# Expert selection of a hybrid decoder trunk: last row tile in halves, comparisons for two row tiles, one-hots signalled singly

## The chip, the core and the metric

The kernel runs on one core of one Trainium2 chip. The metric is the device time of one execution in microseconds (us); the time before is the median of three runs.

## The reference

Two decoder layers over 512 positions of width 1024, all in float32. Each layer has a token mixer (a short gated convolution in layer 0, dilated attention in layer 1) and then a mixture of experts with a two-level choice:

```python
coarse_prob = softmax(t @ w_coarse + b_coarse)            # 4 groups
p_top, g_top = top_k(coarse_prob, 1)
fine_logits = (t @ w_fine + b_fine)[g_top]                # 4 experts of that group
f_val, f_idx = top_k(fine_logits, 2)
gate = p_top * softmax(f_val)
out = sum over the two experts of gate * ((silu(t @ w_gate[e]) * (t @ w_up[e])) @ w_down[e])
```

The result is added to the rows, and after the last layer the rows are normalised (RMSNorm) once more.

## The kernel before

The 512 rows lie as four row tiles of 128 in `h`. Float32 products are made of three products of rounded parts: every operand is split into a rounded part (`_hi`, written by ScalarE) and the rest (`_lo`, written by VectorE), and `product` (L333 to L338) issues hi*hi, hi*lo and lo*hi on TensorE. Each engine runs its own instruction list in the order written, and waits on semaphores; nothing is reordered. SP issues the loads and stores, POOL the gathers and scatters of rows.

The change lies between the mixer's output projection and the experts, once per layer:

- **Rows summed and turned.** `project` (TensorE, L1708) makes the projection; `out_rows` (VectorE, L1085) adds it to `h`, tile by tile. `turn_row` (L1700) transposes a tile in eight pieces of 128 columns into two PSUM banks. ScalarE rounds it from there (`turn_hi`, L771) and VectorE writes the rest (`turn_lo`, L1119). Each is one instruction of 1024 elements in a row for a tile. The tile 3 is summed last; its `turn_row` stands in `router` after the logits of tile 0.
- **Rows normalised and stored.** ScalarE squares and sums a tile (`square`, L764; its order is in `router_rows`, L782), POOL makes `rstd` from it and, for tiles 2 and 3, multiplies by the norm's gain (L717 to L726); ScalarE scales those two tiles (L797), VectorE makes tiles 0 and 1 (`norm_row`). SP stores each to `hn_rows` in DRAM (`store_rows`, L521). After that ScalarE clears `x_rows` (L801) and rounds the first three weight pieces (L810).
- **Logits.** `router` (TensorE, L1737): `logits(r)` does sixteen products for a row tile, eight with the hi part of the rows and eight with the lo part, giving 40 rows (20 logits, in two parts of the weights) by 128. VectorE copies them to SBUF (`logits_copy`, L1147), TensorE turns and folds them to 128 x 20 (`turn_logits`, L1750), VectorE scales them with `rstd` and adds the bias (`logits_scale`, L1152). The order on TensorE is logits 0, turn_row 3, logits 1, logits 2, turn 0, turn 1, logits 3, turn 2, turn 3.
- **Choice.** `route` (VectorE, L1159): every logit is compared with the other three of its group: differences (L1173), comparison (L1175), count (L1178), each one instruction for all four tiles, 320 elements in a row. From the counts come `oh_g`, `used` and `e12` (one-hots of the group and of the two experts).
- **The first expert's rows.** TensorE counts how many rows use each expert (L1770 to L1779). VectorE makes the one-hot columns of the first expert's rows (`first_oh`, four instructions, one semaphore signal after the last, L1197), TensorE multiplies them with the row numbers (L1783), VectorE writes the result to `tok_col` (L1210). Between the one-hots and `tok_col` VectorE does `slot_base`, `e12`, `cand_f` and `slot_i` (L1203 to L1208) for the lists of the later experts.
- **Gather.** `moe_rows` (POOL, L649) waits until `y_rows` and `x_rows` are cleared, all rows are stored, and `tok_col` is written, and then gathers the first expert's rows (L657). Once they are in, SP goes on with the weights (`later_weights`, L444), and TensorE turns the rows (`turn_x`) and starts on the first expert (`first_unit`, L1859).

```python
                pool.wait_ge(x_zeroed, l + 1)
                for stored in hn_stored:
                    pool.wait_ge(stored, 32 * (l + 1))
                pool.wait_ge(first_ready, 3 * l + 3)
```

After that a loop over experts runs at TensorE's pace, and at its end the rows are put together for the next layer or the output.

Of the kernel before, what the change touches and what calls it, by code (L numbers as in the profile page):

```python
# [31 lines left out]
P = 128  # L32
# [27 lines left out]
def build(nc, x, positions, norm_mix, norm_ffn, norm_final, conv_w_in, conv_w, conv_w_out, attn_w_qkv,  # L60
# [19 lines left out]
    with ExitStack() as ctx:  # L80
# [159 lines left out]
        beats = at("beats", [P, NT * 5, 4, 4], F, FG + 12 * KB)  # L240
# [135 lines left out]
        def normed(uc, rev):  # L376

            return rev * 6 + uc < U_OUT or U_QKV <= rev * 6 + uc < U_O

# [22 lines left out]
        def _(sp):  # L402
# [152 lines left out]
            sp.wait_ge(x_lo, 20)  # L555
# [18 lines left out]
        def _(pool):  # L574
# [74 lines left out]
            def moe_rows(l):  # L649
# [6 lines left out]
                pool.wait_ge(first_ready, 3 * l + 3)  # L656
# [84 lines left out]
        def _(act):  # L741
# [29 lines left out]
            def turn_hi(stage, r):  # L771
                act.wait_ge(x_turned, 4 * min(stage, 3) + 4 + r + 1)
                act.activation(xT_hi_all[:, :, r * P:(r + 1) * P],
                               ps[:, 2 * r:2 * r + 2, :].rearrange("p a (k n) -> p (a k) n", n=P), ACT.Copy
                               ).then_inc(x_hi, 1)

# [5 lines left out]
            def router_rows(l, stage):  # L782

                first = 8 * l + 4
                square(0, first, h_ready, 8 * l + 1)
                square(1, first, h_ready, 8 * l + 2)
                turn_hi(stage, 0)
                turn_hi(stage, 1)
                square(2, first, h_ready, 8 * l + 3)
                turn_hi(stage, 2)  # L790
                square(3, first, h_ready, 8 * l + 4)
                turn_hi(stage, 3)
                for r in range(2, NT):
                    act.wait_ge(row_gained, 2 * l + r - 1)
                    act.wait_ge(rstd_ready, first + r + 1)
                    act.wait_ge(hn_stored[r % 2], 32 * l + 16)
                    act.activation(hn[r % 2][:, :].rearrange("p (k q) -> p q k", k=KD),  # L797
                                   gained[r % 2][:, :].rearrange("p (q k) -> p q k", k=KD), ACT.Copy,
                                   scale=rstd[:, r:r + 1]).then_inc(row_scaled, 1)
                act.wait_ge(logits_turned, 4 * l + 4)  # L800
                act.activation(x_rows[:, :].rearrange("p (k n) -> p k n", k=KD),  # L801
                               iota_f[:, :].unsqueeze(1).to_broadcast([P, KD, P]), ACT.Copy, scale=0.0
                               ).then_inc(x_zeroed, 1)
# [236 lines left out]
        def _(dve):  # L1040
# [78 lines left out]
            def turn_lo(stage, r):  # L1119
                dve.wait_ge(x_hi, 4 * stage + 4 + r + 1)  # L1120
                sl = slice(r * P, (r + 1) * P)
                dve.tensor_tensor(xT_lo_all[:, :, sl],
                                  ps[:, 2 * r:2 * r + 2, :].rearrange("p a (k n) -> p (a k) n", n=P),
                                  xT_hi_all[:, :, sl].bitcast(F), ALU.subtract).then_inc(x_lo, 1)

# [33 lines left out]
            def route(l, stage):  # L1159
                logits_copy(l, 0)  # L1160
                logits_copy(l, 1)
                turn_lo(stage, 3)
                logits_copy(l, 2)
                logits_scale(l, 0)
                logits_scale(l, 1)
                logits_copy(l, 3)
                logits_scale(l, 2)
                after(logits_scale(l, 3))

                fours = lg[:, :, :].rearrange("p r (g e) -> p (r g) e", e=4)  # L1170
                fine = lg[:, :, NG:20].rearrange("p r (g e) -> p r g e", g=NG)
                places = place[:, :, :, :].rearrange("p r g e -> p (r g) e")
                after(dve.tensor_tensor(beats[:, :, :, :], fours.unsqueeze(2).to_broadcast([P, NT * 5, 4, 4]),  # L1173
                                        bc(fours, 4), ALU.subtract))
                after(dve.tensor_tensor(beats[:, :, :, :].rearrange("p n i j -> p n (i j)"),  # L1175
                                        beats[:, :, :, :].rearrange("p n i j -> p n (i j)"),
                                        tie[:, :].unsqueeze(1).to_broadcast([P, NT * 5, 16]), ALU.is_ge))
                after(dve.tensor_reduce(places, beats[:, :, :, :], AX.X, ALU.add))  # L1178
# [18 lines left out]
                for r in range(NT):  # L1197
                    ins = dve.tensor_scalar(first_oh[:, r, :], iota_f[:, :], first_pos[:, r:r + 1],
                                            used[:, r, 0:1].bitcast(F), ALU.is_equal, ALU.mult)
                ins.then_inc(first_ready, 1)  # L1200
# [8 lines left out]
                dve.wait_ge(first_ready, 3 * l + 2)  # L1209
# [405 lines left out]
            def heads_lo(j):  # L1615

                dve.wait_ge(x_hi, 16 + j + 1)
                dve.tensor_tensor(xT_lo_all[:, 2 * j:2 * j + 2, :].rearrange("p a n -> p (a n)"), out_blocks(j),
                                  xT_hi_all[:, 2 * j:2 * j + 2, :].rearrange("p a n -> p (a n)").bitcast(F),
                                  ALU.subtract).then_inc(x_lo, 1)  # L1620
# [78 lines left out]
        def _(pe):  # L1699
            def turn_row(summed, r):  # L1700

                pe.wait_ge(h_ready, summed + r + 1)
                for k in range(KD):
                    ins = pe.transpose(ps[:, 2 * r + k // 4, (k % 4) * P:(k % 4 + 1) * P], h[:, r, k::KD],  # L1704
                                       ident[:, :])
                ins.then_inc(x_turned, 1)
# [30 lines left out]
            def router(l):  # L1737
# [3 lines left out]
                def logits(r):  # L1741

                    for n, (xt, ready) in enumerate(((xT_hi_all, x_hi), (xT_lo_all, x_lo))):
                        pe.wait_ge(ready, 8 + 12 * l + r + 1)
                        for k in range(KD):
                            ins = pe.matmul(ps[0:40, logits_bank(r), 0:P], wr2[:, k, :], xt[:, k, r * P:(r + 1) * P],
                                            start=(k == 0 and n == 0), stop=(k == KD - 1 and n == 1))
                    ins.then_inc(logits_done, 1)
# [7 lines left out]
                pe.wait_ge(x_lo, 8 + 12 * l + 1)  # L1756
                logits(0)
                turn_row(8 * l, 3)
                pe.wait_ge(x_lo, 8 + 12 * l + 2)
                logits(1)  # L1760
                pe.wait_ge(x_lo, 8 + 12 * l + 3)
                logits(2)
                turn_logits(0)
                turn_logits(1)
                logits(3)
# [15 lines left out]
                pe.wait_ge(first_ready, 3 * l + 1)  # L1781
                for r in range(NT):
                    ins = pe.matmul(ps[:, 4, 0:2], first_oh[:, r, :], first_id[:, r, :], start=(r == 0),  # L1783
                                    stop=(r == NT - 1))
# [357 lines left out]
            def first_chunk():  # L2142

                for r, kh in ((0, 0), (0, 1), (1, 0), (1, 1), (2, 0), (3, 0), (2, 1), (3, 1)):
                    if r == 0:
                        pe.wait_ge(split_lo, RAW + U_QKV + kh + 1)
                    if kh == 0:
                        pe.wait_ge(x_lo, 12 + r + 1)
# [13 lines left out]
            def turn_trig():  # L2162

                pe.wait_ge(x_lo, 16)
# [49 lines left out]
            project(U_O, 1, xT_hi_all, xT_lo_all, x_lo, (18, 20), ((0, 0), (1, 0), (0, 1), (1, 1)), spread_last)  # L2214
# [23 lines left out]
```

## Time and profile before

| what | us |
|---|---|
| median of three runs | 1371.28 |
| lowest and highest of them | 1370.9 and 1371.29 |
| the profiled execution's own time | 1370.24 |
| its span, first to last instruction | 1368.5 |
| TensorE busy | 1336.5 (98% of the span) |
| VectorE busy | 1106.4 (81%) |
| ScalarE busy | 772.6 (56%) |
| POOL busy | 211.3 (15%) |

The time of an execution is longer than its span by what lies before the first and after the last instruction, 1.7 us. A busy TensorE isn't one at its peak, as its products overlap. The chain that ended last, followed back from the last instruction, tells which work set the end; rows of the timeline give start and duration of each instruction, and in brackets the idle time before it with what ended it.

### The profile page before, as it was taken

The page shows a single profiled execution, that of the slowest core. Times are in us where ns is not written, and L with a number is a line of the kernel's source. Part 1 is how long each engine was busy: PE and PEld are TensorE (multiplying, and loading weights), DVE is VectorE, ACT ScalarE, POOL GpSimd, SP SyncE. Part 2 cuts the span into 40 slices and gives each one's busy share as a digit, 9 for nine tenths or more (in the row PEclk, how much of TensorE's full clock was granted, in tenths as well). Part 3 has the DMA queues.
Part 4 walks back from the last instruction along what each step waited for, and adds up shares of the span by engine and source line. Part 5 has one row for each costly group of instructions (what it writes and reads, how often), then busy time and mean ns, then how long its engine had stood idle before and what let it go on. Part 6 is the DMA issues. An engine that isn't in the chain of part 4 may idle for free.

```text
span 1368.5 us, 20232 instructions
## 1 busy us (share of the span) xinstructions
PE 1336.5 (98%) x6987; PEld 1100.8 (80%) x6987; DVE 1106.4 (81%) x1441; ACT 772.6 (56%) x962; POOL 211.3 (15%) x313
## 2 busy tenths in 40 slices
PE   9999989999999999999999999999998999999996
PEld 7888877888888878888888778888877888888884
DVE  6756369999999997994978778687866999999998
ACT  5232256888888855223358252324925688888883
POOL 4000021111111300321200111111002111111131
PEclk9999998999999999999999999999998999999999
DMA  6338437999999965232201232330045899999994
GB/s 217 122 111 338 154 123 279 375 387 390 393 392 384 383 260 172 73 123 93 93 1 62 85 102 94 97 117 1 4 175 217 299 387 377 397 387 387 391 373 185
DMA packets 85668, 307.91 MB, mean 225 GB/s; under 512 B 12073, under 2 KB 12105, under 8 KB 69220
## 3 DMA queue, kind: packets, MB, share of 16 engines
q1 hardware_dynamic: 76624, 291.19, 57.0%
q0 software_dynamic: 8640, 15.86, 3.1%
q8 instruction: 38, 0.62, 0.2%
q14 instruction: 26, 0.21, 0.0%
q10 hardware_dynamic: 340, 0.02, 0.0%
HBM read 291.19 MB, written 31.46 MB: 236 GB/s over the span
## 4 chain that ended last, share of the span: by engine, by line
PE 90%; DVE 6%; issue 2%; DMA 1%; ACT 1%; SPq 0%; DVEq 0%; POOLq 0%; POOL 0%; ACTq 0%
PE ps L336 26%; PE ps L338 26%; PE ps L337 26%; PE ps L2116 2%; PE ps L2098 2%; PE ps L1812 2%; PE ps L2080 1%; PE ps L2083 1%; DVE W_lo L1065 1%; DVE rope_b L1649 1%; PE ps L1704 1%; DVE h L1354 1%; DMA x_rows<-hn_rows,tok_col 1%; PE ps L1829 1%; PE ps L1846 1%
## 5 line engine op out<-in xcount | busy, mean ns | idle before, releaser
L1274 DVE TENSOR_TENSOR W_lo<-m_raw,W_hi 128x2048 fp32r<-128x2048 f32 x192 | 436.0, 2291 | 45.5 <-ACT W_hi L810 42.3
L336 PE MATMUL ps<-W_hi,xT_hi_all 128*128 128x512 f32 x1016 | 403.8, 397 | 0.9 <-DVE xT_lo_all L1299 0.9
L338 PE MATMUL ps<-W_hi,xT_lo_all 128*128 128x512 f32 x1016 | 397.1, 391 | 0.0
L337 PE MATMUL ps<-W_lo,xT_hi_all 128*128 128x512 f32 x1016 | 395.4, 389 | 0.0
L810 ACT ACTIVATE W_hi<-m_raw 128x2048 fp32r<-128x2048 f32 x192 | 367.2, 1914 | 34.5 <-PE ps L338 33.5
L756 ACT ACTIVATE W_hi<-raw,mix_gain 128x512 fp32r<-128x512 f32 x192 | 123.2, 713 | 292.1 <-issue 282.6
L336 PEld LDWEIGHTS ps<-W_hi,xT_hi_all 128*128 128x128 f32 x1016 | 190.5, 188 | 44.6 <-issue 2.2
L338 PEld LDWEIGHTS ps<-W_hi,xT_lo_all 128*128 128x128 f32 x1016 | 190.7, 188 | 41.7
L337 PEld LDWEIGHTS ps<-W_lo,xT_hi_all 128*128 128x128 f32 x1016 | 190.9, 188 | 36.5
L336 PE MATMUL ps<-xT_hi_all,W_hi 128*128 128x512 f32 x560 | 219.5, 392 | 0.5 <-DVE c_gate L1472 0.4
L338 PE MATMUL ps<-xT_hi_all,W_lo 128*128 128x512 f32 x560 | 218.0, 389 | 0.0
L337 PE MATMUL ps<-xT_lo_all,W_hi 128*128 128x512 f32 x560 | 218.0, 389 | 0.0
L1065 DVE SCALAR_TENSOR_TENSOR W_lo<-raw,mix_gain,W_hi 128x512 fp32r<-128x512 f32 x192 | 144.4, 813 | 89.2 <-ACT W_hi L756 88.8
L1649 DVE TENSOR_TENSOR rope_b<-ps,turned_trig 32x512 f32<-32x512 f32 x192 | 131.9, 687 | 2.6
L336 PEld LDWEIGHTS ps<-xT_hi_all,W_hi 128*128 128x128 f32 x560 | 105.1, 188 | 26.0 <-issue 2.2
L338 PEld LDWEIGHTS ps<-xT_hi_all,W_lo 128*128 128x128 f32 x560 | 105.1, 188 | 22.1
L337 PEld LDWEIGHTS ps<-xT_lo_all,W_hi 128*128 128x128 f32 x560 | 105.1, 188 | 21.4
L715 POOL TENSOR_TENSOR qkT<-rope_a,rope_b 128x512 f32<-128x512 f32 x48 | 67.1, 1397 | 348.1 <-DVE rope_b L1649 348.1
L586 POOL TENSOR_SCALAR msq<-ssq 128x1 f32<-128x1 f32 x20 | 5.1, 254 | 341.5 <-ACT square_out L768 341.5
L827 ACT ACTIVATE xT_hi_all<-ps 128x1024 fp32r<-128x1024 f32 x30 | 30.8, 1028 | 40.8 <-PE ps L1812 40.8
L678 POOL COPY dest_col<-dest_list 128x1 int32 x28 | 18.2, 649 | 179.9 <-ACT y_rows_sb L848 179.9
L1577 DVE COPY probT<-ps 128x512 f32<-128x512 f32 (+1 forms) x48 | 30.6, 664 | 18.0 <-PE ps L2098 18.0
(280 smaller groups left out, 1378.5 us busy)
## 6 DMA issues: line engine op xcount, KB each, us to landing
m_raw<-in_w_gate_dram SPq DMA_DIRECT2D x64, 1024.0 KB, 7.6
m_raw<-in_w_up_dram SPq DMA_DIRECT2D x64, 1024.0 KB, 9.1
m_raw<-in_w_down_dram SPq DMA_DIRECT2D x64, 1024.0 KB, 8.2
raw<-in_attn_w_qkv_dram SPq DMA_DIRECT2D x36, 1024.0 KB, 5.1
raw<-in_conv_w_in_dram SPq DMA_DIRECT2D x11, 1024.0 KB, 5.3
y_rows<-zero_rows SPq DMA_DIRECT2D x2, 4096.0 KB, 17.7
y_pick<-y_rows SPq DMA_DIRECT2D x16, 512.0 KB, 7.1
raw<-in_conv_w_out_dram SPq DMA_DIRECT2D x4, 1024.0 KB, 7.5
```

What stands on the lines that cost most here:

```text
L336: pe.matmul(o, a_hi, b_hi, start=first, stop=False)
L337: pe.matmul(o, a_hi, b_lo, start=False, stop=False)
L338: return pe.matmul(o, a_lo, b_hi, start=False, stop=last)
L715: pool.tensor_tensor(o, i0, i1, ALU.add).then_inc(qkT_ready, 1)
L756: ins = act.activation(W_hi[uc % SPLIT][:, k, :], raw[uc % RAW][:, k, :], ACT.Copy, scale=norm_weight(uc, rev, k))
L810: act.activation(MW_hi[c % MSPLIT][:, :, :], m_raw[c % MRAW][:, :, :], ACT.Copy).then_inc(s["hi"], 1)
L827: act.activation(xT_hi_all[:, at:at + 2, :].rearrange("p a n -> p (a n)"), ps[:, 2:4, :].rearrange("p a n -> p (a n)"), ACT.Copy).then_inc ...
L1065: ins = dve.scalar_tensor_tensor(out=W_lo[uc % SPLIT][:, k, :], in0=raw[uc % RAW][:, k, :], scalar=norm_weight(uc, rev, k), in1=W_hi[uc % ...
L1274: dve.tensor_tensor(MW_lo[c % MSPLIT][:, :, :], m_raw[c % MRAW][:, :, :], MW_hi[c % MSPLIT][:, :, :].bitcast(F), ALU.subtract).then_inc(s[ ...
L1577: dve.tensor_copy(probT[u % TURNED][:, hd, k0:S], ps[:, bank, k0:S]).then_inc(pt_ready, 1)
L1649: ins = dve.tensor_tensor(rope_b[b % 2][dst:dst + 32, :], ps[src:src + 32, b, :], turned_trig[src:src + 32, 1, :], ALU.mult)
L1812: ins = pe.transpose(ps_r[:, 2 + k // 4, (k % 4) * P:(k % 4 + 1) * P], x_rows_r[:, k * P:(k + 1) * P], ident_r[:, :])
```

## The change

- **Tile 3 in halves.** `turn_row` for tile 3 signals after four of its eight transposes and again at the end. ScalarE rounds the two halves one by one (`last_turn_hi`), ahead of `square(3)` instead of behind it; VectorE writes the rests one by one (`last_turn_lo`), right after the first logits' copy and ahead of the second. `logits(3)` waits for the halves one by one.
- **Logits of tile 3.** Its products with the hi part are placed between the turns of logits 0 and 1, those with the lo part after the turn of logits 1.
- **Comparisons.** Differences, comparison and count become two sets of three, for the tiles 0 and 1 and for 2 and 3, 160 elements in a row. The first set stands after the scaling of tile 1; the copy of logits 3 stands between its comparison and its count. The buffer `beats` moves from a place shared with `square_out` to one of the raw weight buffers, another one in each layer, with a wait for the last reader of it.
- **One-hots.** Each `first_oh` signals by itself, and TensorE's product for a tile waits for its own.
- The counts that other waits use are adapted (one more signal for each turned tile 3, three more for the one-hots).

```diff
 lg = temp("lg", [P, NT, 20])
-beats = at("beats", [P, NT * 5, 4, 4], F, FG + 12 * KB)
+beats_of = [at(f"beats{l}", [P, NT * 5, 4, 4], F, DR + 8 * KB * l) for l in range(2)]
 place = temp("place", [P, NT, 5, 4])
...
     return rev * 6 + uc < U_OUT or U_QKV <= rev * 6 + uc < U_O
+def tile_count(stage, r):
+    return 4 * stage + 4 + r + 1 + (stage > 1)
 def logits_bank(r):
...
             pool.wait_ge(stored, 32 * (l + 1))
-        pool.wait_ge(first_ready, 3 * l + 3)
+        pool.wait_ge(first_ready, 6 * l + 6)
         pool.indirect_dma_start(x_rows[:, :], None, hn_dram,
...
     def turn_hi(stage, r):
-        act.wait_ge(x_turned, 4 * min(stage, 3) + 4 + r + 1)
+        act.wait_ge(x_turned, tile_count(min(stage, 3), r))
         act.activation(xT_hi_all[:, :, r * P:(r + 1) * P],
                        ps[:, 2 * r:2 * r + 2, :].rearrange("p a (k n) -> p (a k) n", n=P), ACT.Copy
                        ).then_inc(x_hi, 1)
+    def last_turn_hi(stage):
+        for kh in range(2):
+            act.wait_ge(x_turned, tile_count(min(stage, 3), NT - 1) + kh)
+            act.activation(xT_hi_all[:, 4 * kh:4 * kh + 4, (NT - 1) * P:],
+                           ps[:, 6 + kh, :].rearrange("p (k n) -> p k n", n=P), ACT.Copy).then_inc(x_hi, 1)
     def half_rows_hi(kh, r):
...
         turn_hi(stage, 2)
+        last_turn_hi(stage)
         square(3, first, h_ready, 8 * l + 4)
-        turn_hi(stage, 3)
         for r in range(2, NT):
...
     def turn_lo(stage, r):
-        dve.wait_ge(x_hi, 4 * stage + 4 + r + 1)
+        dve.wait_ge(x_hi, tile_count(stage, r))
         sl = slice(r * P, (r + 1) * P)
         dve.tensor_tensor(xT_lo_all[:, :, sl],
                           ps[:, 2 * r:2 * r + 2, :].rearrange("p a (k n) -> p (a k) n", n=P),
                           xT_hi_all[:, :, sl].bitcast(F), ALU.subtract).then_inc(x_lo, 1)
+    def last_turn_lo(stage, kh):
+        dve.wait_ge(x_hi, tile_count(stage, NT - 1) + kh)
+        ks, cols = slice(4 * kh, 4 * kh + 4), slice((NT - 1) * P, S)
+        dve.tensor_tensor(xT_lo_all[:, ks, cols], ps[:, 6 + kh, :].rearrange("p (k n) -> p k n", n=P),
+                          xT_hi_all[:, ks, cols].bitcast(F), ALU.subtract).then_inc(x_lo, 1)
     def half_rows_lo(kh, r):
...
     def route(l, stage):
+        beats = beats_of[l]
+        dve.wait_ge(split_lo, RAW + (U_QKV if l == 0 else U_END))
+        def differences(t):
+            fours = lg[:, 2 * t:2 * t + 2, :].rearrange("p r (g e) -> p (r g) e", e=4)
+            after(dve.tensor_tensor(beats[:, 10 * t:10 * t + 10], fours.unsqueeze(2).to_broadcast([P, 10, 4, 4]),
+                                    bc(fours, 4), ALU.subtract))
+        def comparisons(t):
+            pairs = beats[:, 10 * t:10 * t + 10].rearrange("p n i j -> p n (i j)")
+            after(dve.tensor_tensor(pairs, pairs, tie[:, :].unsqueeze(1).to_broadcast([P, 10, 16]), ALU.is_ge))
+        def places(t):
+            return dve.tensor_reduce(place[:, 2 * t:2 * t + 2, :, :].rearrange("p r g e -> p (r g) e"),
+                                     beats[:, 10 * t:10 * t + 10], AX.X, ALU.add)
         logits_copy(l, 0)
+        last_turn_lo(stage, 0)
+        last_turn_lo(stage, 1)
         logits_copy(l, 1)
-        turn_lo(stage, 3)
         logits_copy(l, 2)
         logits_scale(l, 0)
-        logits_scale(l, 1)
+        after(logits_scale(l, 1))
+        differences(0)
+        comparisons(0)
         logits_copy(l, 3)
+        places(0)
         logits_scale(l, 2)
         after(logits_scale(l, 3))
-        fours = lg[:, :, :].rearrange("p r (g e) -> p (r g) e", e=4)
-        fine = lg[:, :, NG:20].rearrange("p r (g e) -> p r g e", g=NG)
-        places = place[:, :, :, :].rearrange("p r g e -> p (r g) e")
-        after(dve.tensor_tensor(beats[:, :, :, :], fours.unsqueeze(2).to_broadcast([P, NT * 5, 4, 4]),
-                                bc(fours, 4), ALU.subtract))
-        after(dve.tensor_tensor(beats[:, :, :, :].rearrange("p n i j -> p n (i j)"),
-                                beats[:, :, :, :].rearrange("p n i j -> p n (i j)"),
-                                tie[:, :].unsqueeze(1).to_broadcast([P, NT * 5, 16]), ALU.is_ge))
-        after(dve.tensor_reduce(places, beats[:, :, :, :], AX.X, ALU.add))
+        differences(1)
+        comparisons(1)
+        after(places(1))
         after(dve.tensor_scalar(oh_g[:, :, :], place[:, :, 0, :], 0.0, None, ALU.is_equal))
...
         for r in range(NT):
-            ins = dve.tensor_scalar(first_oh[:, r, :], iota_f[:, :], first_pos[:, r:r + 1],
-                                    used[:, r, 0:1].bitcast(F), ALU.is_equal, ALU.mult)
-        ins.then_inc(first_ready, 1)
+            dve.tensor_scalar(first_oh[:, r, :], iota_f[:, :], first_pos[:, r:r + 1],
+                              used[:, r, 0:1].bitcast(F), ALU.is_equal, ALU.mult).then_inc(first_ready, 1)
         dve.wait_ge(pos_done, l + 1)
...
         slot = dve.tensor_copy(slot_i[:, :, :], cand_f[:, :, :])
-        dve.wait_ge(first_ready, 3 * l + 2)
+        dve.wait_ge(first_ready, 6 * l + 5)
         dve.tensor_scalar(tok_col[:, :], ps[:, 4, 0:1], float(2 * S), None, ALU.add).then_inc(first_ready, 1)
...
 def _(pe):
-    def turn_row(summed, r):
+    def turn_row(summed, r, halves=False):
         pe.wait_ge(h_ready, summed + r + 1)
         for k in range(KD):
             ins = pe.transpose(ps[:, 2 * r + k // 4, (k % 4) * P:(k % 4 + 1) * P], h[:, r, k::KD],
                                ident[:, :])
+            if halves and k == 3:
+                ins.then_inc(x_turned, 1)
         ins.then_inc(x_turned, 1)
...
         pe.wait_ge(wr_ready, l + 1)
-        def logits(r):
-            for n, (xt, ready) in enumerate(((xT_hi_all, x_hi), (xT_lo_all, x_lo))):
-                pe.wait_ge(ready, 8 + 12 * l + r + 1)
+        def logits(r, parts=(0, 1)):
+            for n in parts:
+                xt, ready = ((xT_hi_all, x_hi), (xT_lo_all, x_lo))[n]
+                pe.wait_ge(ready if r == NT - 1 else x_lo, 8 + 13 * l + r + 1)
                 for k in range(KD):
+                    if r == NT - 1 and k == 4:
+                        pe.wait_ge(ready, 8 + 13 * l + r + 2)
                     ins = pe.matmul(ps[0:40, logits_bank(r), 0:P], wr2[:, k, :], xt[:, k, r * P:(r + 1) * P],
                                     start=(k == 0 and n == 0), stop=(k == KD - 1 and n == 1))
-            ins.then_inc(logits_done, 1)
+            if n == 1:
+                ins.then_inc(logits_done, 1)
         def turn_logits(r):
...
                       ).then_inc(logits_turned, 1)
-        pe.wait_ge(x_lo, 8 + 12 * l + 1)
         logits(0)
-        turn_row(8 * l, 3)
-        pe.wait_ge(x_lo, 8 + 12 * l + 2)
+        turn_row(8 * l, 3, True)
         logits(1)
-        pe.wait_ge(x_lo, 8 + 12 * l + 3)
         logits(2)
         turn_logits(0)
+        logits(3, (0,))
         turn_logits(1)
-        logits(3)
+        logits(3, (1,))
         turn_logits(2)
...
                   start=True, stop=True).then_inc(pos_done, 1)
-        pe.wait_ge(first_ready, 3 * l + 1)
         for r in range(NT):
+            pe.wait_ge(first_ready, 6 * l + r + 1)
             ins = pe.matmul(ps[:, 4, 0:2], first_oh[:, r, :], first_id[:, r, :], start=(r == 0),
```

## Rows read from the trace of the kernel before

**Rows 1.** The page: the span, and the chain that ended last, by engine.

```profile
span 1368.5 us, 20232 instructions
...
PE 90%; DVE 6%; issue 2%; DMA 1%; ACT 1%; SPq 0%; DVEq 0%; POOLq 0%; POOL 0%; ACTq 0%
```

**Rows 2.** The chain in order of time, selections and first products: start us, us, what.

```profile
196.04 0.41 PE ps L1753 x2
...
203.58 4.67 DMA x_rows<-hn_rows,tok_col
...
209.83 2.05 PE ps L1864 x4
...
213.58 1.09 PE ps L1870 x4
...
1066.02 1.50 PE ps L1870 x4
```

**Rows 3.** Timeline of TensorE, layer 0: start us, us, engine, line, operation, out<-in, count.

```profile
193.96 0.62 PE L1753 MATMUL ps<-fold,lgT 40*128 40x20 f32 x4
194.51 0.68 PE L1746 MATMUL ps<-xT_hi_all,wr 128*40 128x128 f32 x8
195.03 0.64 PE L1746 MATMUL ps<-xT_lo_all,wr 128*40 128x128 f32 x8
...
201.35 1.02 PE L1783 MATMUL ps<-first_id,first_oh 128*128 128x2 f32 x4 [1.73 <-DVE first_oh L1198]
...
208.30 1.25 PE L1812 MATMUL ps<-ident_r,x_rows_r 128*128 128x128 f32 x8 [0.91 <-DMA x_rows<-hn_rows,tok_col]
```

**Rows 4.** Timeline of VectorE, layer 0, from the last rounding to `tok_col`.

```profile
193.32 1.21 DVE L1122 TENSOR_TENSOR xT_lo_all<-ps,xT_hi_all 128x1024 fp32r<-128x1024 f32 x1
...
195.70 0.28 DVE L1150 COPY lgT<-ps 40x128 f32<-40x128 f32 x1 [0.69 <-PE ps L1746]
...
196.54 0.24 DVE L1156 SCALAR_TENSOR_TENSOR lg<-ps,rstd,bias_r 128x20 f32<-128x20 f32 x1 [0.21 <-PE ps L1753]
196.82 0.49 DVE L1173 TENSOR_TENSOR beats<-lg 128x320 f32<-128x320 f32 x1
...
198.39 0.17 DVE L1179 TENSOR_SCALAR oh_g<-place 128x16 f32<-128x16 f32 x1
...
200.19 1.12 DVE L1198 TENSOR_SCALAR first_oh<-iota_f,first_pos,used 128x128 fp32r<-128x128 f32 x4
...
202.12 0.17 DVE L1208 CAST slot_i<-cand_f 128x8 int32<-128x8 f32 x1
202.41 0.16 DVE L1210 TENSOR_SCALAR tok_col<-ps 128x1 int32<-128x1 f32 x1
```

**Rows 5.** Timeline of VectorE, layer 0: operations of 128 and of 256 elements.

```profile
201.47 0.29 DVE L1205 TENSOR_TENSOR e<-e,slot_base 128x128 f32<-128x128 f32 x1
...
204.07 0.42 DVE L1221 TENSOR_TENSOR blk_oh<-blk_oh,dest_id 128x256 fp32r<-128x256 f32 x1
```

**Rows 6.** Timeline of ScalarE, layer 0.

```profile
190.94 1.06 ACT L768 ACTIVATE square_out<-h 128x1024 f32<-128x1024 f32 x1 [1.10 <-DVE h L1081]
...
192.15 1.02 ACT L773 ACTIVATE xT_hi_all<-ps 128x1024 fp32r<-128x1024 f32 x1
...
195.40 2.05 ACT L797 ACTIVATE hn<-gained,rstd 128x1024 f32<-128x1024 f32 x1 [0.16 <-POOL gained L725]
...
209.08 1.10 ACT L823 ACTIVATE xT_hi_all<-ps 128x512 fp32r<-128x512 f32 x2 [5.39 <-PE ps L1812]
```

**Rows 7.** Transfers of `hn`: the tile's landing times, and row 3's store (issues, 197.4:203.3).

```profile
DMA to landing us min/median/max: 2.0/2.6/4.6
...
hn_rows<-hn SPq DMA_DIRECT2D x1, 512.0 KB, 2.6
```

**Rows 8.** Stretches: us, busy us of each engine (instructions), granted clock, DMA share, GB/s.

```profile
208.00:214.00 6.00, 5.43 (x18) 4.40 (x19) 5.93 (x7) 2.52 (x4) 2.82 (x2) 0.52 0.42 134
214.00:220.00 6.00, 6.00 (x27) 4.70 (x26) 5.53 (x9) 5.49 (x6) 0.38 (x1) 1.00 0.90 301
```

More of the change, by code:

```diff
@@ L554, in _ @@
                       64 if j == 2 else 0)
-            sp.wait_ge(x_lo, 20)
+            sp.wait_ge(x_lo, 21)
             sp.dma_start(h[:, :, :], h_dram.rearrange("r p d -> p r d")).then_inc(h_back, 16)
@@ L1615, in heads_lo @@
             def heads_lo(j):
-                dve.wait_ge(x_hi, 16 + j + 1)
+                dve.wait_ge(x_hi, 17 + j + 1)
                 dve.tensor_tensor(xT_lo_all[:, 2 * j:2 * j + 2, :].rearrange("p a n -> p (a n)"), out_blocks(j),
@@ L2147, in first_chunk @@
                     if kh == 0:
-                        pe.wait_ge(x_lo, 12 + r + 1)
+                        pe.wait_ge(x_lo, 13 + r + 1)
                     for k in range(4):
@@ L2162, in turn_trig @@
             def turn_trig():
-                pe.wait_ge(x_lo, 16)
+                pe.wait_ge(x_lo, 17)
                 pe.wait_ge(trig_turned, 1)
@@ L2213, in _ @@
                 attend(s)
-            project(U_O, 1, xT_hi_all, xT_lo_all, x_lo, (18, 20), ((0, 0), (1, 0), (0, 1), (1, 1)), spread_last)
+            project(U_O, 1, xT_hi_all, xT_lo_all, x_lo, (19, 21), ((0, 0), (1, 0), (0, 1), (1, 1)), spread_last)
             router(1)
```

## The prediction, made before the change was run

> **What bounds it now.** I read the page first: TensorE holds 90% of the chain that ended last and VectorE 6% [rows 1], so nearly every microsecond of the span is a product that could not start sooner, and a change pays only where TensorE stands waiting. The change touches one such place per layer: the expert selection, from the last output-projection product to the first expert product. I followed layer 0 (190 to 214 us) through the chain and then engine by engine; layer 1 repeats the pattern row for row, its first products 852.4 us later [rows 2].
>
> On the chain the stretch is: the last logits' copy, its turn on TensorE, the last scaling, the comparisons, the one-hots, the token column, and then the gather of the expert's rows, 4.67 us from issue to landing [rows 2]. TensorE's first transposes of gathered rows end 0.91 us of idle that the gather released [rows 3]. So what counts is when VectorE has written `tok_col` (202.41 us, L1210 [rows 4]), provided that POOL waits for nothing else by then. Everything after the gather follows it: the transposes, the first expert's products, the weights that SP loads once the rows are in. A gain or loss at `tok_col` goes through to the end, twice.
>
> **The change, part by part.**
>
> *Turning tile 3 in halves.* What TensorE gains is bounded by its own idle time. After logits 2 it does both turns from 193.96, the hi products of logits 3 from 194.51, the lo products from 195.03 [rows 3]. The lo part of tile 3 was finished at 193.32 + 1.21 = 194.53 [rows 4], half a microsecond before it was needed. The logits are held by TensorE's own queue, not by the rounding. The halves cost VectorE and ScalarE one more instruction each, both while TensorE is at logits 1 and 2. I take 0 and no gain.
>
> *The hi products of logits 3 placed ahead of turn 1.* In 0.55 us TensorE did two turns and the change over to logits [rows 3]. With one turn ahead, the hi products start about 0.3 us later than 193.96, take their 0.52, and turn 1 starts at about 194.85. One turn needs 0.41 us until its result is there [rows 2], so scale 1 can start at about 195.37 (0.1 after, as scale 3 at 196.54 does). Before, turn 1 was over by 194.6.
>
> *Comparisons for two tiles at a time.* VectorE takes its instructions in order, and the differences and comparisons of tiles 0 and 1 now stand **ahead of copy 3**. No row has an operation of 160 elements in a row; the nearest are 0.29 us for 128 and 0.42 for 256 [rows 5], and 0.49 for 320 [rows 4]. I take 0.32, in line with both, the outer ones being the bounds; with the 0.03 us between dependent operations, one costs 0.35 to 0.36 where a whole one costs 0.52 (three from 196.82 to 198.39). Then: scale 1 at 195.37; differences at 195.65 (0.28 on, as 196.54 to 196.82); comparisons 196.01; copy 3 at 196.36, although its logits are ready near 195.9. Copy 3 stood at 195.70 and scale 3 at 196.54, 0.84 later, because TensorE's turn lies between [rows 4]; so scale 3 now starts at 197.20. From there 0.28 and three halves of 0.36: the one-hot of the group starts at 198.56 instead of 198.39. The path is about **0.17 us longer**: it sheds 3 x 0.165 = 0.50 of comparisons and gains 0.66 through the late copy 3. What is late next is scale 3, behind copy 3.
>
> *One-hots signalled one by one.* Four of them take 1.12 us from 200.19 to 201.31 [rows 4], and four products took 201.35 to 202.37 [rows 3]. Three products now lie beside the one-hots, and the last result comes near 201.75, 0.6 us sooner. But `tok_col` stands behind four operations on VectorE, the last of which (`slot_i`) starts at 202.12 [rows 4]. It doesn't need that one's result, so it may start between 202.12 and the end at 202.29; I take 202.20: a gain of **0.21 us** where the product order alone would give 0.6. Three more signals are not work of their own.
>
> *Scaling of row 3 moved.* On ScalarE square 3 ran from 190.94, ahead of turn 3 at 192.15 [rows 6]. Now the halves come first. A half takes about 0.6 us [rows 6]; the second ends near 192.8 and square 3 starts 1.8 us late. POOL's rstd and gain, ScalarE's row, SP's store, the clearing of `x_rows` and the first three weight roundings all move by 1.8 us. Row 3 was written by 195.40 + 2.05 = 197.45 [rows 6] and stored 2.6 us later [rows 7], at 200.1; now at 201.9. The gather waits for that store and for `tok_col`, which would be complete at 202.57 - 0.04 = 202.53. So 0.6 us of 2.5 us of cover are left, and it costs nothing. SP has only loads behind this store that wait for the gather anyway; the last rounding ends 1.8 us later, near 205.5, before ScalarE is needed for the rows at 209.08 [rows 6]. Without this cover the price is one for one.
>
> *The comparisons' buffer and the renumbered waits.* `beats` moves to the raw weights, whose last reader is an earlier instruction of VectorE itself; that wait and the new counts cost nothing.
>
> **The sum.** Per layer 0.17 lost and 0.21 gained at `tok_col`: -0.04 us, for two layers -0.1 us. The profiled execution took 1370.24 us (span 1368.5 and 1.7 around it), so the sum makes 1370.1 of it. It lies 1.0 us under the median of the three runs, 1371.28; on their scale I forecast **1371.2 us**, no change. A measurement of this kernel can tell about 0.2%, 2.7 us. For the bounds: five half operations per layer lie on this path; with 0.29 each (instead of 0.32) two layers gain 0.3, with 0.42 they lose 1.0. That gives 1370.9 to 1372.2 for this case alone.
>
> **Rivals.**
>
> *The halves do pay.* If turn 1 is as early as before, tiles 0 and 1 are compared while TensorE is at logits 3, copy 3 waits for its logits alone (195.93), scale 3 starts at 196.77 and only three halves follow: 196.77 + 0.28 + 1.07 = 198.12, 0.27 us less, with the one-hots 0.48 per layer, together 1370.3 us. For it speaks that VectorE sat idle 0.69 us before copy 3 [rows 4]; against it the order on TensorE, which puts eight products before turn 1. The Trainium skill, "Perfetto Trace Analysis", section "Optimizing Scalar/DVE Operations", says that where such an engine is not saturated but makes bubbles on others, breaking up its instructions may let work complete sooner. By that rule this rival would be the forecast; the idle time in the rows agrees with its condition, and I follow the order of the queues instead. Chance 0.13.
>
> *The store of row 3 becomes the gather's wait* (slower). Place: POOL's wait on the stored rows. It decides as soon as the store lands over 2.5 us later than before, 0.6 more than I count. Stores from these tiles took up to 4.6 us instead of 2.6 [rows 7]; at that the gather is 1.4 us late per layer: 1371.2 + 2.8 = 1374.0; with a store 1 us late it is 1372.0. For it: cover shrinks from 2.5 to 0.6 us in both layers. Against: the queues are empty of other transfers there, and the store is one of eight alike with a median of 2.6. Chance 0.10.
>
> *The clock rises at another time.* Between 208 and 214 us the granted clock is 0.52, from 214 on 1.00 [rows 8]: the first expert's products run at the lower of the two levels, 1.2 GHz, 2.05 us for four [rows 2], where four take 0.9 at 2.4 GHz (27 instructions in 6.00 us [rows 8]). In layer 0 the third group took 1.09, in layer 1 1.50 [rows 2]: the rise came at different points after the start. The twelve products of layer 0 took 4.84 us, from 209.83 to 214.67 [rows 2], against 2.7 at the higher level; so a rise that the moved waits bring forward gives a layer up to 2.1 us, and one put off takes 0.2 us for each further product. I take 2 us either way: 1369.2 to 1373.2. Nothing in the change aims at it. Chance 0.09.
>
> *The change doesn't do what it says*, in that one of the moved waits is met so late that TensorE idles at logits 3: the cost would stay under the 0.6 us of a half. Chance 0.03.
>
> **How the numbers follow.** The forecast has 0.65. The range 1369.8 to 1372.8 takes in its bounds, the first rival, the mild end of the second and half of the third. Faster by over 0.2% needs the clock in both layers: 0.03. Slower by over 0.2% needs the late store at its worst, or the clock: 0.05. Within: 0.92.
>
> **What would show it.** Right: the first half's differences start near 195.65 and copy 3 only after them, with its logits waiting; scale 3 some 0.65 us later than before; three operations near 0.32 us; `tok_col` following `slot_i` with no wait; the gather issued within 0.2 us of before. Wrong: scale 1 not waiting for turn 1 (the first rival); POOL waiting past `tok_col` for the rows (the second); the group of twelve first products of another length (the third).

## The result, and the profile after

The changed kernel is slower. Its median is 1373.35 us over 19 runs (1372.08 to 1374.3), that of the kernel before 1370.73 us over 19 runs beside them (1369.8 to 1371.88). The ratio is 1.0020, with a 95% interval from 1.0014 to 1.0026: 2.6 us, where no change was forecast. The profiled execution took 1373.65 us, with a span of 1371.9.

The page of the kernel after, span and chain by engine, answers to [rows 1]:

```profile
span 1371.9 us, 20242 instructions
...
PE 88%; DVE 8%; DMA 2%; issue 2%; ACT 1%; SPq 0%; POOLq 0%; DVEq 0%; POOL 0%; ACTq 0%
```

TensorE's share of the chain is 88% where it was 90%, and VectorE's 8% where it was 6%. Two hundredths of the span are 27 us, ten times the loss, and the kernel of run 1 below has the same two shares without the loss, so they don't tell where it arose. The timeline does. That of VectorE and POOL in the kernel after, layer 0 (start us, us, engine, line, operation, out<-in, form, count, in brackets the idle time before and its releaser), answers to [rows 4]:

```profile
195.20 2.36 POOL L729 TENSOR_TENSOR gained<-h,gain 128x1024 f32<-128x1024 f32 x1
...
195.89 0.24 DVE L1174 SCALAR_TENSOR_TENSOR lg<-ps,rstd,bias_r 128x20 f32<-128x20 f32 x1 [0.69 <-PE ps L1788]
196.16 1.58 DVE L1182 TENSOR_TENSOR beats<-lg 128x160 f32<-128x160 f32 x1
197.77 0.32 DVE L1187 TENSOR_TENSOR beats<-beats,tie 128x160 f32<-128x160 f32 x1
198.13 0.28 DVE L1168 COPY lgT<-ps 40x128 f32<-40x128 f32 x1
...
198.97 0.24 DVE L1174 SCALAR_TENSOR_TENSOR lg<-ps,rstd,bias_r 128x20 f32<-128x20 f32 x1 [0.18 <-PE ps L1788]
199.24 0.32 DVE L1182 TENSOR_TENSOR beats<-lg 128x160 f32<-128x160 f32 x1
...
200.31 0.17 DVE L1209 TENSOR_SCALAR oh_g<-place 128x16 f32<-128x16 f32 x1
...
204.06 0.17 DVE L1237 CAST slot_i<-cand_f 128x8 int32<-128x8 f32 x1
204.14 0.15 DVE L1239 TENSOR_SCALAR tok_col<-ps 128x1 int32<-128x1 f32 x1
```

Here is the loss. The same instruction, L1182, with the same shape, took 1.58 us for tiles 0 and 1 and 0.32 for tiles 2 and 3. It shows no idle time before it; it is simply long. It ran while POOL multiplied tile 3 by the gain (L729, 195.20 to 197.56) and ended at 197.74, 0.18 us after POOL did. The first differences come out 1.26 us too long, and layer 1 repeats it: POOL from 1049.73 to 1052.09, and

```profile
1049.73 2.36 POOL L729 TENSOR_TENSOR gained<-h,gain 128x1024 f32<-128x1024 f32 x1
1050.70 1.58 DVE L1182 TENSOR_TENSOR beats<-lg 128x160 f32<-128x160 f32 x1
```

Twice 1.26 is 2.5 us, and 2.6 were measured. TensorE waits for it as late as its turn of logits 3; timeline of TensorE in the kernel after:

```profile
195.39 0.40 PE L1788 MATMUL ps<-fold,lgT 40*128 40x20 f32 x2
...
198.47 0.40 PE L1788 MATMUL ps<-fold,lgT 40*128 40x20 f32 x2 [1.75 <-DVE lgT L1168]
```

Since a layer starts some tenths earlier or later from one profile to the next, times are set against its first logits product from here on (layer 0 before: 190.01; after: 190.50; layer 1: 1042.89 and 1045.04). The chain of waits of the kernel after in order of time (start us, us, what) answers to [rows 2]:

```profile
196.16 1.59 DVE beats L1182
...
205.29 4.47 DMA x_rows<-hn_rows,tok_col
...
211.33 2.05 PE ps L1897 x4
```

The gather follows `tok_col` as before and takes no longer in itself (4.47 us, before 4.67 [rows 2]); what is late, is late from the differences on. Set against the layer's start, `tok_col` came at 12.40 us before and 13.64 after in layer 0, and the first expert product at 19.82 [rows 2] and 20.83; in layer 1 that product came at 19.38 and 20.84. These are 1.0 and 1.46 us, 2.5 together; the shorter gather takes 0.2 off the first, and a slower turn, of which more below, adds 0.2 to the second. (The spans of the two profiled executions lie 3.4 us apart; the other 0.9 arose outside the selections, and the medians lie 2.6 apart.)

**Two theories.** *POOL*: a VectorE instruction that reads both operands from SBUF cannot run while POOL's multiplication does. Before, that multiplication was over at 195.37, ahead of the first such instruction of the choice (196.82 [rows 4]), as the timeline of POOL in the kernel before has it:

```profile
192.97 2.40 POOL L725 TENSOR_TENSOR gained<-h,gain 128x1024 f32<-128x1024 f32 x1
```

The change puts square 3 behind the halves and so moves POOL's work on top of the differences, which the change brings forward. *The instruction itself*: the first differences are long because of their new shape, the new place of `beats`, or what stands ahead of them.

### The profile page after: what moved, and what is told of

Read it like the earlier page. It is cut to its first block, busy times and chain, and to the rows that moved or that the text cites. A ratio compares the mean times of both kernels' runs of the same rounds, so it can differ in the third digit from the quotient of the medians.

```text
span 1371.9 us, 20242 instructions
## 1 busy us (share of the span) xinstructions
PE 1337.5 (97%) x6987; PEld 1102.0 (80%) x6987; DVE 1110.5 (81%) x1449; ACT 772.0 (56%) x964; POOL 205.6 (15%) x313
## 4 chain that ended last, share of the span: by engine, by line
PE 88%; DVE 8%; DMA 2%; issue 2%; ACT 1%; SPq 0%; POOLq 0%; DVEq 0%; POOL 0%; ACTq 0%
PE ps L336 26%; PE ps L338 25%; PE ps L337 25%; PE ps L2149 2%; PE ps L2131 2%; PE ps L1845 1%; PE ps L2113 1%; PE ps L2116 1%; DVE W_lo L1076 1%; DVE W_lo L1303 1%; DVE rope_b L1678 1%; PE ps L1733 1%; DVE h L1383 1%; PE ps L1862 1%; PE ps L1879 1%
## 5 line engine op out<-in xcount | busy, mean ns | idle before, releaser
L719 POOL TENSOR_TENSOR qkT<-rope_a,rope_b 128x512 f32<-128x512 f32 x48 | 63.7, 1328 | 351.1 <-DVE rope_b L1678 351.1
```

Of the source, the lines that this page charges most:

```text
L719: pool.tensor_tensor(o, i0, i1, ALU.add).then_inc(qkT_ready, 1)
```

## The experiments

**1. Square 3 ahead again.** One line of the kernel after goes back:

```diff
-                last_turn_hi(stage)
                 square(3, first, h_ready, 8 * l + 4)
+                last_turn_hi(stage)
```

> The changed kernel with square 3 put back ahead of the two roundings of tile 3 on ScalarE, so that POOL's multiplication of tile 3 by the gain runs as early as before the change. Theory (POOL): VectorE's differences, both operands from SBUF, cannot run while POOL's multiplication runs. Then the first differences take 0.32 us instead of 1.58 in both layers, POOL's multiplication is over before they start, and the time is that of the kernel before within 0.5 us, 1370.7, by the sum of the prediction. Rival (place): the 1.58 us belong to the operation itself, its new buffer in the raw weights or its short first half. Then it still takes 1.58 us and the time stays near 1373.3.

Measured: 1370.55 us over 11 runs (1369.35 to 1371.4), ratio to before 1.0000 (0.9991 to 1.0009). The loss is gone. Timeline of VectorE and POOL of this kernel, layer 0:

```profile
193.20 2.39 POOL L729 TENSOR_TENSOR gained<-h,gain 128x1024 f32<-128x1024 f32 x1
...
195.91 0.32 DVE L1182 TENSOR_TENSOR beats<-lg 128x160 f32<-128x160 f32 x1
196.27 0.32 DVE L1187 TENSOR_TENSOR beats<-beats,tie 128x160 f32<-128x160 f32 x1
196.63 0.28 DVE L1168 COPY lgT<-ps 40x128 f32<-40x128 f32 x1
...
197.47 0.24 DVE L1174 SCALAR_TENSOR_TENSOR lg<-ps,rstd,bias_r 128x20 f32<-128x20 f32 x1 [0.19 <-PE ps L1788]
...
198.81 0.17 DVE L1209 TENSOR_SCALAR oh_g<-place 128x16 f32<-128x16 f32 x1
```

POOL was done at 195.59, and shape, buffer and neighbours of the differences are the changed kernel's: the instruction itself is cleared. But ScalarE's order moved too, so the next run leaves that alone.

**2. POOL's multiplication cut, order as after.**

```diff
+                    n = D if r == 2 else 8
-                    pool.tensor_tensor(gained[r % 2][:, :], h[:, r, :], gain[:, :], ALU.mult
+                    pool.tensor_tensor(gained[r % 2][:, 0:n], h[:, r, 0:n], gain[:, 0:n], ALU.mult
...
-                                   gained[r % 2][:, :].rearrange("p (q k) -> p q k", k=KD), ACT.Copy,
+                                   (gained[0][:, :] if r == 2 else h[:, r, :]).rearrange("p (q k) -> p q k", k=KD), ACT.Copy,
```

> The changed kernel with POOL's multiplication of tile 3 cut to 8 columns and all else in its place; ScalarE scales tile 3 without the gain, which is left out for these rows. Theory (POOL): the first differences take 0.32 us in both layers, and the time falls from 1373.3 to about 1370.8. Rival (place): 1.58 us and 1373.3, since order, buffer and length are those of the change.

Measured: 1370.48 us over 10 runs (1369.89 to 1372.93), ratio 1.0003 (0.9994 to 1.0012). Timeline of POOL and VectorE:

```profile
194.77 0.20 POOL L730 TENSOR_TENSOR gained<-h,gain 128x8 f32<-128x8 f32 x1
...
195.74 0.32 DVE L1183 TENSOR_TENSOR beats<-lg 128x160 f32<-128x160 f32 x1
```

The halves stand ahead of square 3 as in the kernel after, and the loss is gone with POOL's 2.36 us (ScalarE's scaling of tile 3, which had to wait for POOL, moves forward with the cut). So the cost isn't in the late square, but in what POOL does during the differences.

**3. The kernel before, with a second multiplication on POOL** over the whole differences:

```diff
+                pool.wait_ge(row_scaled, 2 * l + 1)
+                pool.tensor_tensor(gained[0][:, :], h[:, NT - 1, :], gain[:, :], ALU.mult).then_inc(ident_ready, 1)
...
+                dve.wait_ge(ident_ready, l + 2)
```

> The kernel before, with POOL's multiplication of tile 3 done a second time into a buffer that nobody reads any more, so that POOL is busy from about 195.4 to 197.8 us, while VectorE's differences (320 elements, 0.49 us) start at 196.82. Theory (POOL): they end only about 0.2 us after POOL's second multiplication, at 198.0, 1.2 us instead of 0.49, and the kernel loses 0.7 us per layer, 1372.1. Rival (place): 0.49 us and 1370.7, as this kernel has the old buffer and the whole operation.

Measured: 1371.85 us over 10 runs (1371.06 to 1373.46), ratio 1.0012 (1.0003 to 1.0021). Timeline of POOL and VectorE:

```profile
195.00 2.35 POOL L728 TENSOR_TENSOR gained<-h,gain 128x1024 f32<-128x1024 f32 x1
...
196.50 1.20 DVE L1175 TENSOR_TENSOR beats<-lg 128x320 f32<-128x320 f32 x1
```

None of the change is in this kernel, and its differences take 1.20 us where they took 0.49 [rows 4]. In the time, twice 0.71 us are 1.4, and 1.6 were measured. The effect can be put in as well as taken out.

**4. Which VectorE instructions wait?** In one kernel a reduction that reads one operand from SBUF is placed ahead of the first differences of the kernel after:

```diff
+                after(dve.tensor_reduce(best[:, 0:2, :].rearrange("p r g -> p (r g)"),
+                                        lg[:, 0:2, :].rearrange("p r (g e) -> p (r g) e", e=4), AX.X, ALU.max))
                 differences(0)
```

> The changed kernel with a maximum over the scaled logits of tiles 0 and 1 (one operand, from SBUF, 40 elements in a row; its result is overwritten later) ahead of the first differences, while POOL's multiplication of tile 3 runs. Theory (two operands): only an operation with both operands from SBUF waits for POOL. Then the maximum takes about 0.2 us, and the differences behind it still end about 0.2 us after POOL's multiplication, in some 1.35 us; the time stays near 1373.3. Rival (any read of SBUF): the maximum itself takes about 1.4 us and the differences 0.32.

Timeline of POOL and VectorE:

```profile
195.96 2.36 POOL L729 TENSOR_TENSOR gained<-h,gain 128x1024 f32<-128x1024 f32 x1
...
196.93 0.20 DVE L1200 TENSOR_REDUCE best<-lg 128x10 f32<-128x40 f32 x1
197.15 1.35 DVE L1182 TENSOR_TENSOR beats<-lg 128x160 f32<-128x160 f32 x1
```

The reduction took 0.20 us with POOL at work on both sides of it; the differences behind it ended 0.18 us after POOL. The scaling of tile 1 above, whose matrix operand is in PSUM, took the same 0.24 us inside POOL's instruction (195.89) as outside (198.97). Nor is it the kind of instruction: the rests of a tile are a `TENSOR_TENSOR` too, with one operand in PSUM and one in SBUF, and in the kernel before all twelve took 1.20 to 1.23 us, though those at 193.32 [rows 4] and 1046.20 ran wholly inside a multiplication of POOL's. (The one time, 1375.33 us beside 1370.66, is more than was expected. The selections are not the cause: `tok_col` came 13.64 and 13.85 us after the layer's first logits product, in the kernel after 13.64 and 13.87. What made the rest longer stays open.)

**5 and 6. Which POOL instructions do it?** First a copy (one operand) for the multiplication of tile 3:

```diff
-                    pool.tensor_tensor(gained[r % 2][:, :], h[:, r, :], gain[:, :], ALU.mult
-                                       ).then_inc(row_gained, 1)
+                    if r == 2:
+                        ins = pool.tensor_tensor(gained[0][:, :], h[:, r, :], gain[:, :], ALU.mult)
+                    else:
+                        ins = pool.tensor_copy(gained[1][:, :], h[:, r, :])
+                    ins.then_inc(row_gained, 1)
```

> The changed kernel with POOL's multiplication of tile 3 replaced by a copy of the same 1024 columns, one operand instead of two; the gain is left out for these rows. Theory (POOL's any vector operation blocks): the first differences still end about 0.2 us after POOL's copy does, whatever the copy takes. Rival (only a POOL operation with two operands blocks): the differences take 0.32 us although the copy runs beside them, and the time is about 1370.7.

Measured: 1371.29 us, one execution, beside 1370.66. The loss in the differences was gone, but it told nothing of the question: the copy took 1.04 us, not the length of the multiplication, and ended at 196.65, when the differences had run for 0.05 us. Then two copies in a row:

```diff
-                        ins = pool.tensor_copy(gained[1][:, :], h[:, r, :])
+                        pool.tensor_copy(gained[1][:, :], h[:, r, :]).then_inc(ident_ready, 1)
+                        pool.wait_ge(ident_ready, l + 2)
+                        ins = pool.tensor_copy(gained[1][:, :], h[:, r, :])
```

> The kernel after, with POOL's gain multiplication of tile 3 (2.36 us, two operands from SBUF) replaced by two copies of the tile one after the other (one operand from SBUF; one such copy took 1.04 us). The gain is left out for these rows. The copies should run from about 195.6 to 197.8 and so lie over the first differences, which start near 196.6 (at 195.6 to 196.6 one copy alone ended just as they began). Theory 'a VectorE operation with two operands in SBUF waits for any POOL instruction that reads SBUF': the first differences take 1.0 to 1.4 us and end about 0.2 us after a copy does. Rival 'only a POOL instruction with two operands does it': they take 0.32 us as alone. A third outcome: they start between the two copies and wait for one of them only.

Timeline of POOL and VectorE (one execution, 1371.59 us beside 1369.79):

```profile
195.51 1.04 POOL L732 COPY gained<-h 128x1024 f32<-128x1024 f32 x1
...
196.49 0.32 DVE L1187 TENSOR_TENSOR beats<-lg 128x160 f32<-128x160 f32 x1
...
196.61 1.10 POOL L734 COPY gained<-h 128x1024 f32<-128x1024 f32 x1
...
196.85 1.04 DVE L1192 TENSOR_TENSOR beats<-beats,tie 128x160 f32<-128x160 f32 x1
```

The third outcome, but for the instruction that waits: the differences slipped in where the first copy ended, and the comparison behind them, which also reads two operands from SBUF, took 1.04 us instead of 0.32 and ended 0.18 us after the second copy. One operand on POOL's side is enough; layer 1 repeats it (1.04 us at 1049.84). The differences themselves, which had begun 0.12 us ahead of the second copy, were not held.

**7. The one-hots' signals alone**, in the kernel before (the part of the diff on `first_oh` and its counts, nothing else).

> The kernel before with the one-hots signalled one by one and nothing else. By the prediction's step: tok_col follows slot_i without a wait, 0.21 us earlier per layer, 0.4 us in all, 1370.3. Rival: it follows the products, 0.6 us earlier per layer, 1369.5.

Measured: 1370.23 us over 11 runs beside 1370.26, ratio 0.9999 (0.9990 to 1.0008). The time doesn't tell; the timeline of TensorE and VectorE does:

```profile
200.49 1.14 PE L1782 MATMUL ps<-first_id,first_oh 128*128 128x2 f32 x4 [0.96 <-DVE first_oh L1198]
...
202.02 0.17 DVE L1207 CAST slot_i<-cand_f 128x8 int32<-128x8 f32 x1
202.10 0.15 DVE L1209 TENSOR_SCALAR tok_col<-ps 128x1 int32<-128x1 f32 x1
```

The products are through at 201.63, yet `tok_col` stands behind `slot_i`; it came 0.21 us sooner than before in each layer.

**8. Copy 3 ahead of the first differences**, with square 3 ahead too:

```diff
+                logits_copy(l, 3)
                 differences(0)
                 comparisons(0)
-                logits_copy(l, 3)
```

> The changed kernel with square 3 first on ScalarE (so that POOL is out of the way) and copy 3 put ahead of the first differences. By the prediction's step, copy 3 then starts when its logits are ready, about 0.5 us sooner than behind the comparisons, and scale 3 about 0.3 us sooner, with the first half of the comparisons inside TensorE's turn; 0.6 us over two layers less than with square 3 first alone, 1369.9. Rival: copy 3's place is worth nothing, since VectorE does the same work in any order, and the time stays at 1370.5.

Measured: 1371.12 us over 11 runs (1370.22 to 1371.77), ratio 1.0002 (0.9993 to 1.0011). Timeline of VectorE:

```profile
196.94 0.28 DVE L1168 COPY lgT<-ps 40x128 f32<-40x128 f32 x1 [0.37 <-PE ps L1780]
197.15 0.31 DVE L1182 TENSOR_TENSOR beats<-lg 128x160 f32<-128x160 f32 x1
197.49 0.33 DVE L1187 TENSOR_TENSOR beats<-beats,tie 128x160 f32<-128x160 f32 x1
197.85 0.32 DVE L1190 TENSOR_REDUCE place<-beats 128x40 f32<-128x160 f32 x1
```

Copy 3 came 0.38 us sooner, and scale 3 no sooner (7.29 us against 7.22 in run 1): the comparisons passed over now stand ahead of scale 3 instead. Merely trading places gains nothing.

**9. The halves put into VectorE's gaps**, TensorE and ScalarE in the order of before: differences of tiles 0 and 1 ahead of copy 3, their comparison behind it, one count for all, one-hots signalled singly.

```diff
                 logits_scale(l, 0)
-                logits_scale(l, 1)
+                after(logits_scale(l, 1))
+                differences(0)
                 logits_copy(l, 3)
+                comparisons(0)
                 logits_scale(l, 2)
                 after(logits_scale(l, 3))
...
+                differences(1)
+                after(comparisons(1))
+                after(dve.tensor_reduce(place[:, :, :, :].rearrange("p r g e -> p (r g) e"), beats[:, :, :, :], AX.X,
+                                        ALU.add))
```

> The kernel before with two parts of the change put where VectorE was idle: the differences of tiles 0 and 1 ahead of copy 3, their comparison behind it, the differences and the comparison of tiles 2 and 3 after scale 3, one count for all four tiles; and the one-hots signalled one by one. TensorE's and ScalarE's order stays as before the change, and so does the turning of tile 3. POOL's multiplication ends at 195.4, so that the first differences wait for it until about 195.55 at most, before copy 3 is due at 195.70. Theory: the group's one-hot starts 0.33 us earlier and tok_col 0.54 us, 1.1 us in all, 1369.2. Rival: copy 3 is pushed back by the differences by as much as they take, and only the one-hots' 0.4 us are left, 1369.9.

Measured: 1370.46 us over 11 runs (1369.31 to 1372.1), ratio 0.9998 (0.9989 to 1.0007). Timeline of VectorE:

```profile
195.03 0.50 DVE L1165 TENSOR_TENSOR beats<-lg 128x160 f32<-128x160 f32 x1
195.75 0.28 DVE L1150 COPY lgT<-ps 40x128 f32<-40x128 f32 x1 [0.23 <-PE ps L1753]
```

`oh_g` came 0.27 us sooner than before and `tok_col` 0.47 and 0.50, each a little less than expected, and POOL shows here as well: the first differences started at 195.03, inside POOL's multiplication, and took 0.50 us instead of 0.32; it cost nothing there, as copy 3 behind them still waited 0.23 us for TensorE. This is the best order seen, but its 1.0 us on the path can't be told from before in the time.

## Why the prediction was wrong

**The step that failed** is "Scaling of row 3 moved", with its "it costs nothing". It followed everything that moves with square 3, POOL's gain multiplication included, but asked of each only who waits for its *result*. On that count it was right: row 3's store was issued at 199.66 and landed 2.6 us later, at 202.26, while `tok_col` ended at 204.29. POOL issued the gather 1.00 us after that, as before (1.01). From the timelines of SP and POOL in the kernel after:

```profile
199.66 0.32 SPq L531 DMA_DIRECT2D hn_rows<-hn  x1
...
205.29 1.36 POOL L661 DMA_INDIRECT x_rows<-hn_rows,tok_col  x1 [7.73 <-DVE tok_col L1239]
```

Never asked was what VectorE does in the microseconds into which POOL's instruction moved. Both were to be had from the trace of before: POOL's 192.97 and the forecast's own 1.8 us make 194.8, with 2.40 us an end at 197.2, and the differences were forecast at 195.65. The missing term is 1.26 us in each layer.

What POOL's instruction does to VectorE's, runs 1 to 6 show. The Trainium skill, "SBUF — State Buffer", section "Who interferes with whom", states it: VectorE's second read interface to SBUF is also GpSimd's (POOL's), an exclusive lock for a whole instruction, so a VectorE instruction with two SBUF inputs contends with a GpSimd instruction that reads SBUF, and one with at most one such input (outside the modes that use both ports) doesn't. The traces agree on each point they reach: 1.58 us for two inputs against 0.20 for the one-input reduction. That was the rule that spoke against this change, and the prediction did not weigh it.

**The other steps held.** Run 1 is the change without the stall, and without the late square 3 (the late store can thus be read from the kernel after alone). Set back by the 0.24 us by which its layer 0 starts later, its timeline reads: differences 195.67 (forecast 195.65), comparison 196.03 (196.01), copy 3 196.39 (196.36), scale 3 197.23 (197.20), group one-hot 198.57 (198.56). A half operation took 0.32 us as taken. So the group one-hot is 0.18 us later than before, where 0.17 was said; the one-hots' signals gave the 0.21 us that were said (run 7); `tok_col` came 0.04 and 0.06 us sooner than before in the two layers of run 1, where the sum said 0.04; and without the stall the time is that of before (1370.55 us), as forecast.

**The rivals.** That the halves pay fell: scale 1 waited 0.69 us for TensorE's turn (195.89). The late store was near in time (1374.0 forecast) but by another mechanism, as the landing shows. The clock is seen in two places. In layer 1, after the stall, the turn of logits 3 took 0.61 us instead of the 0.40 of layer 0, at a granted clock of 0.50 (1.2 GHz). Windows of the kernel after, around that turn (us, busy of PE, PEld, DVE, ACT, POOL, granted clock, DMA share, GB/s):

```profile
1050.60:1052.90 2.30, 0.65 (x8) 0.45 (x5) 2.20 (x5) 1.03 (x2) 1.49 (x1) 0.92 0.53 217
1052.90:1053.90 1.00, 0.61 (x2) 0.50 (x2) 0.60 (x4) 1.00 (x1) 0.00 (x0) 0.50 0.07 25
```

TensorE had stood idle 1.76 us ahead of it (in layer 0 1.75, and the turn took 0.40 all the same). This is 0.2 us of the layer's 1.46, and goes with the stall: in run 1 the same turn took 0.40. The other place is the sign that the prediction named, the twelve first products, behind the stretch measured above: they took 5.28 us in layer 0 (before 4.84) and 4.73 in layer 1 (before 5.25). They did come out at other lengths, but one layer lost 0.44 us where the other gained 0.52, so in this pair of executions they add nothing to the loss.

## What to carry to other kernels

When a step moves, put each of its instructions at its new time on every engine, and look at what the *other* engines do then, not only at who waits for the result. In a trace, an instruction that is several times longer than its like and has no idle time before it is the sign: look for the POOL instruction that ends just ahead of its end. Work for POOL belongs beside VectorE instructions that read at most one operand from SBUF, or into stretches where VectorE has slack.

## What was unexpected in the hardware

The wait lasts to the end of POOL's instruction, and its size can be worked out from start times. In each case the waiting instruction ended its own undisturbed length less 0.14 us after POOL's did: 0.18 us for 160 elements (0.32 alone; runs 4 and 6 and the kernel after, 0.19 in run 9), 0.35 for 320 elements (0.49 alone; run 3, POOL's end 197.35, its own 197.70). So the loss is POOL's end, less the start of the VectorE instruction, less 0.14: 197.56 - 196.16 - 0.14 = 1.26 in the kernel after, 197.35 - 196.50 - 0.14 = 0.71 in run 3. The same formula gives nothing in run 5 (196.65 - 196.60 - 0.14 is below zero), where indeed the differences took 0.32. In run 9 POOL ended at 195.34, and 195.34 - 195.03 - 0.14 = 0.17 stands against the 0.18 seen. Two lengths are all that was measured, and POOL's instruction had begun first each time. Where VectorE's had, in run 6, the differences took their 0.32 us, and POOL's second copy 1.10 us where the first took 1.04, in both layers; whether POOL waited there was not tested.

Not every instruction of POOL's holds VectorE: its issue of the gather (205.29 to 206.65 in the kernel after) lay over a `TENSOR_TENSOR` with two operands in SBUF (`blk_oh`, L1248), which took 0.42 us at 205.40, and 0.41 at 207.19 with POOL idle.

Also unexpected: a POOL copy of 1024 columns took 1.04 us where its multiplication of as many took 2.36, so exchanging one for the other moved the very overlap that it was to test.
